# Decoder block with product-key experts: shorter run of paired picks, and two gate weight pieces loaded and summed early

## The chip, the cores and the metric

The kernel runs on all 8 cores of one Trainium2 chip. Each core computes one block of 128 tokens of the output and none talks to another. The metric is device time in microseconds (us) of the slowest core. An engine is named as in the profile: PE is TensorE, DVE VectorE, ACT ScalarE, POOL GpSimd, SP SyncE. SPq and POOLq are the DMA queues that SP and POOL issue to.

## The reference

```python
mod = silu(c) @ w_ada + b_ada                     # six rows of 1024: shift1, scale1, gate1, shift2, scale2, gate2
h = x * (1 + scale1) + shift1
mix = concat(window_attention(h @ w_in), causal_pools(h @ w_in)) @ w_out
x = layer_norm(ALPHA * x + (1 + gate1) * mix)
h2 = x * (1 + scale2) + shift2
q = h2 @ w_pq                                     # 8 heads, two halves of 128
s1, s2 = q[..., 0, :] @ k1.T, q[..., 1, :] @ k2.T # 128 keys each
# per head: top 16 of s1 and of s2, top 16 of their sums -> 16 expert numbers e and softmax gates g
hid = einsum('td,tkd->tk', h2, u[e])              # 128 experts per token, rows of 1024
y = einsum('tk,tkd->td', gelu(hid) * g, v[e])
out = layer_norm(ALPHA * x + (1 + gate2) * y)
```

All data are float32. Each token has 8 x 16 = 128 experts of its own, each with a row of u and a row of v.

## The kernel before

**Stages.** The first 110 us load weights, form the modulation rows, do attention and pooling, and end in h2. Then come the query products (`queries(h)`, L764, eight of them), the routing on VectorE (`route_keys`, `route_picks`, `share`), and a long loop over 128 picks. A pick k is one expert for each of the 128 tokens: GpSimd gathers a row of u beside a row of v for each token (`gather_pick`, L418, 1 MB), VectorE multiplies u by h2 and sums (`hidden(k)`, L1199), ScalarE makes the GELU (L524), the weight and a diagonal matrix of the weights (`weights(k)`, L441), and TensorE multiplies the diagonal by v and adds it up in PSUM.

**Pairs and single picks.** Up to pick PAIRED = 120 the picks go two at a time: `add_pair` (L794) uses 64x64 diagonals of two picks side by side, with 16 records of matmul for the two, and adds into banks 4 to 7. From there on each pick goes alone: `add_half` (L779), a 128x128 diagonal and 4 records of matmul per pick, into banks 2 and 3. After single pick FOLD_AT = PAIRED + 4, `fold_pairs` (L804, 8 records) adds the pairs' banks to banks 2 and 3. For that ScalarE copies the banks to `paired` (the tile is named score) after the weights of pick PAIRED + 1. The last two picks are interleaved by halves, and `z` at L1290 takes half 0 as soon as it is done, then half 1.

**The ring.** The rows gathered go to 15 slots of 1 MB. ORDER (`ring_order`) is the list of turns: picks, 8 UP turns (rows of u of 16 common keys, issued at L397), 8 DOWN turns (their rows of v, `add_hot`, L903, after picks 103, 105, ..., 117) and 4 MOD turns. Turn t uses slot t % 15, and from turn 15 on it waits until TensorE has released turn t - 15 (`slot_free`). The first 15 turns wait for whatever lay in the slot before (`slot_of`): the input and output weights, w_ada pieces, or query weights, the latter by `q_done`.

**The second gate.** gate2 = silu(c) @ w_ada[GATE2] + bias is done on TensorE in 4 pieces of 1 MB (2 chunks of 128 rows each). A piece takes a turn of the ring after picks 59, 65, 71 and 77 (MOD_AFTER). SP issues its load at L347 once the slot is free, `add_modulation` (L914) does 8 records of matmul into banks 0 and 1, and after the fourth a bias row is added (L622). ScalarE copies the result to `gate` at pick GATE_AT = 80. The first gate and the other modulations are instead summed on VectorE, chunk by chunk (`sum_chunks`, L1012).

**The spread.** After picks 58 to 89, VectorE builds one-hot rows (L1220) and TensorE turns them into weights of the common keys (`spread`, L890, 8 records a call, two calls ahead of each pair). When the last is done, VectorE finishes `hot_weight` and `rows_to_load` (L1238, L1243), which the DOWN gathers wait for.

**Order around the query weights.** SP issues its loads in one fixed order: ..., SHIFT2 pieces, the 8 query weight loads (L343, 1 MB each), the four gate pieces (L347), the output. VectorE, after h2, does `route(0)`, `route_keys(1)`, `share(0)`, then `hidden(k)` for all k with `route_picks(1)` after k = 3 and `share(1)` (L1188) after k = 5. TensorE does the eight queries, with four pairs after query 7, then walks ORDER.

## Time and profile before

| what | value |
|---|---|
| median of 3 runs | 550.16 us (546.25 to 552.73) |
| the profiled execution, its own time | 550.78 us |
| its span, first to last instruction of the slowest core (core 6) | 549.0 us |
| spans of the 8 cores | 525.4 to 549.0 us |
| PE, DVE, ACT, POOL busy (core 6) | 439.0, 352.3, 172.2, 206.0 us |
| moved by DMA on core 6 | 167.99 MB, mean 306 GB/s |

The page and, where no core is named, all rows are of core 6. An engine's busy time is no bound by itself: the kernel has stages with different limits. Times of rows are microseconds from the start of the span. A "granted clock" is a share of TensorE's full 2.4 GHz; 0.50 is its lower level of 1.2 GHz, and a value between is either a mean over both levels or a level that the chip granted.

### The profile page before, as it was taken

The numbers are of one execution on the slowest core, as the hardware profiler recorded it, in microseconds if no ns is written. First come the engines' busy times: TensorE is split into PE (matmuls) and PEld (weight loads), VectorE is DVE, ScalarE is ACT, GpSimd is POOL, SyncE is SP. The second block draws the span as 40 slices with busy tenths as digits, with TensorE's granted clock in tenths as the row PEclk, the third lists the DMA queues.
The fourth block names the chain that finished last, engine by engine and source line by source line (L and its number), as shares of the span: only waits on it lengthen the run. The fifth ranks groups of instructions, "written<-read, shape, count | busy, mean of one in ns | idle before, by whom it ended". The sixth has DMA issues, their size and how long they took to land.

```text
span 549.0 us, 6943 instructions; the slowest of 8 cores (525.4 to 549.0 us)
## 1 busy us (share of the span) xinstructions
PE 439.0 (80%) x2347; PEld 241.9 (44%) x2347; DVE 352.3 (64%) x1030; ACT 172.2 (31%) x515; POOL 206.0 (38%) x184
## 2 busy tenths in 40 slices
PE   2559988959867786886746578999999979998692
PEld 0346553459845444554431134564646523332230
DVE  6750868857669884958598865764626593332355
ACT  1100270001163456534442622321222263231250
POOL 6000000211637466354423452332324587786001
PEclk9999998969999999899887687656566778879797
DMA  8999999997999999999999999998776899999961
GB/s 249 340 330 336 343 342 341 335 337 232 343 320 337 334 322 319 318 348 331 341 329 316 339 337 336 342 319 267 238 234 192 264 322 315 323 332 333 325 239 38
DMA packets 30530, 167.99 MB, mean 306 GB/s; under 512 B 7802, under 2 KB 8186, under 8 KB 12975
## 3 DMA queue, kind: packets, MB, share of 16 engines
q0 software_dynamic: 23280, 121.73, 67.1%
q1 hardware_dynamic: 7056, 45.70, 24.3%
q8 instruction: 18, 0.29, 0.2%
q10 hardware_dynamic: 160, 0.13, 0.1%
q14 instruction: 16, 0.13, 0.1%
HBM read 196.31 MB, written 0.52 MB: 359 GB/s over the span
## 4 chain that ended last, share of the span: by engine, by line
PE 44%; DMA 29%; issue 10%; DVE 10%; ACT 4%; POOL 1%; POOLq 0%; SPq 0%; DVEq 0%; another core or an unknown queue 0%; ACTq 0%
PE ps L794 15%; DMA w_in_then_mix_then_wpq<-in_uv_dram,expert_u 10%; DMA w_ada_pieces<-in_w_ada_dram 8%; PE ps L890 7%; PE ps L764 6%; DMA w_in_then_mix_then_wpq<-in_uv_dram,mixed_expert_u 6%; DMA w_out_then_wpq<-in_uv_dram,mixed_expert_u 5%; PE ps L665 3%; PE ps L721 3%; PE ps L914 3%; PE ps L903 2%; DVE w_in_then_mix_then_wpq L1199 1%; PE ps L856 1%; DVE early L1012 1%; ACT diag L441 1%
## 5 line engine op out<-in xcount | busy, mean ns | idle before, releaser
L524 ACT ACTIVATE act_u<-hid 128x1 f32<-128x1 f32 x128 | 25.6, 200 | 170.1 <-DVE w_in_then_mix_then_wpq L1199 69.2
L794 PE MATMUL ps<-w_in_then_mix_then_wpq,diag 64*64 64x512 f32 x304 | 58.6, 793 | 21.2 <-ACT diag L441 21.2
L794 PE MATMUL ps<-w_ada_pieces,diag 64*64 64x512 f32 x264 | 59.7, 761 | 14.5 <-ACT diag L441 14.5
L794 PE MATMUL ps<-w_out_then_wpq,diag 64*64 64x512 f32 x240 | 55.5, 733 | 8.4 <-ACT diag L441 8.3
L890 PEld LDWEIGHTS ps<-early 128*128 128x128 f32 x256 | 43.1, 261 | 19.8 <-issue 18.0
L418 POOL DMA_INDIRECT w_ada_pieces<-in_uv_dram,expert_u x26 | 28.8, 1107 | 47.2 <-DVE expert_u L1177 22.3
L1012 DVE SCALAR_TENSOR_TENSOR early<-w_ada_pieces,c_act,early 128x1024 f32<-128x1024 f32 x33 | 43.0, 1303 | 4.8 <-DMA w_ada_pieces<-in_w_ada_dram 3.6
L397 POOL DMA_INDIRECT w_out_then_wpq<-in_uv_dram,up_u x8 | 9.2, 1152 | 97.2 <-DVE hot_row L1092 95.1
L890 PE MATMUL ps<-early 128*128 128x16 f32 x256 | 44.2, 318 | 0.4 <-issue 0.4
L1199 DVE SCALAR_TENSOR_TENSOR w_ada_pieces<-w_ada_pieces,h 128x1024 f32<-128x1024 f32 x26 | 31.5, 1224 | 18.3 <-DMA w_ada_pieces<-in_uv_dram,expert_u 17.4
L1220 DVE TENSOR_TENSOR early<-mix_const,iota_row 128x512 f32<-128x512 f32 x32 | 22.1, 689 | 32.4 <-PE ps L890 32.4
L418 POOL DMA_INDIRECT w_in_then_mix_then_wpq<-in_uv_dram,expert_u x24 | 26.4, 1101 | 36.2 <-PE ps L794 24.2
L1199 DVE SCALAR_TENSOR_TENSOR w_in_then_mix_then_wpq<-w_in_then_mix_then_wpq,h 128x1024 f32<-128x1024 f32 x25 | 30.1, 1222 | 14.0 <-DMA w_in_then_mix_then_wpq<-in_uv_dram,expert_u 12.0
L441 ACT ACTIVATE early<-ps 128x1024 f32<-128x1024 f32 x21 | 21.5, 1023 | 54.4 <-PE ps L856 36.7
L418 POOL DMA_INDIRECT w_in_then_mix_then_wpq<-in_uv_dram,mixed_expert_u x16 | 23.5, 1467 | 28.8 <-PE ps L794 21.7
L794 PEld LDWEIGHTS ps<-w_in_then_mix_then_wpq,diag 64*64 64x64 f32 x304 | 14.0, 164 | 43.3 <-ACT diag L441 27.2
L665 PE MATMUL ps<-w_in_then_mix_then_wpq,early 128*128 128x512 f32 (+1 forms) x80 | 30.9, 548 | 0.7 <-DVE early L1027 0.7
L866 PE MATMUL ps<-h2T,early 128*128 128x128 f32 x256 | 31.0, 275 | 0.0
L794 PEld LDWEIGHTS ps<-w_ada_pieces,diag 64*64 64x64 f32 x264 | 14.4, 158 | 37.3 <-ACT diag L441 20.2
L866 PEld LDWEIGHTS ps<-h2T,early 128*128 128x128 f32 x256 | 29.8, 192 | 0.0
L1199 DVE SCALAR_TENSOR_TENSOR w_out_then_wpq<-w_out_then_wpq,early 128x1024 f32<-128x1024 f32 x15 | 18.3, 1221 | 17.4 <-DMA w_out_then_wpq<-in_uv_dram,mixed_expert_u 17.4
L418 POOL DMA_INDIRECT w_out_then_wpq<-in_uv_dram,expert_u x17 | 21.0, 1236 | 22.5 <-PE ps L794 14.0
(250 smaller groups left out, 885.6 us busy)
## 6 DMA issues: line engine op xcount, KB each, us to landing
w_ada_pieces<-in_w_ada_dram SPq DMA_DIRECT2D x22, 1024.0 KB, 10.7
w_in_then_mix_then_wpq<-in_w_pq_dram SPq DMA_DIRECT2D x5, 1024.0 KB, 21.7
w_out_then_wpq<-in_w_out_dram SPq DMA_DIRECT2D x2, 2048.0 KB, 31.8
w_in_then_mix_then_wpq<-in_w_qkv_dram SPq DMA_DIRECT2D x4, 768.0 KB, 17.1
w_ada_pieces<-in_w_pq_dram SPq DMA_DIRECT2D x3, 1024.0 KB, 8.5
w_in_then_mix_then_wpq<-in_w_pin_dram SPq DMA_DIRECT2D x1, 2048.0 KB, 25.2
early<-in_xT_dram SPq DMA_DIRECT2D x1, 1024.0 KB, 12.7
w_out_then_wpq<-in_w_ada_dram SPq DMA_DIRECT2D x1, 1024.0 KB, 11.2
```

What stands on the lines that cost most here:

```text
L418: pool.indirect_dma_start(slots[slot], None, d["uv"], bass.IndirectOffsetOnAxis(ap=index, axis=0), bounds_check=KEYS * KEYS - 1, oob_is_er ...
L441: copy = lambda dst, src, scale=1.0: nc.scalar.activation(dst, src, ACT.Copy, scale=scale)
L524: nc.scalar.activation(act_u[:, k:k + 1], hid[:, k:k + 1], ACT.Gelu).then_inc(gelu_done, 1)
L665: last = mm(bank(b)[:, 0:width], hT[:, j, block_of * P:(block_of + 1) * P], w[:, j, src:src + width], start=(j == 0), stop=(j == DC - 1))
L721: last = mm(bank(half), mixT[:, j, :], w_out[:, j, half * NB:(half + 1) * NB], start=(start and j == js[0]), stop=(not start and j == js[-1]))
L764: last = mm(bank(2 + e)[:, a * P:(a + 1) * P], wpq[h][:, j, a * HALF_Q:(a + 1) * HALF_Q], h2T[:, j, :], start=(j == 0), stop=(j == DC - 1))
L794: last = mm(bank(4 + 2 * r + half)[cols, :], tile_diag[rows_r, (k + c) % 8, :], slot[rows_r, D + half * NB:D + (half + 1) * NB], start=(k ...
L866: last = mm(bank(2 + c // 4 % 2)[:, (c % 4) * P:(c % 4 + 1) * P], uT[:, c % 2, j, :], h2T[:, j, :], start=(j == 0), stop=(j == DC - 1))
L890: last = mm(bank(2 + g % 2)[:, (t % GROUP) * HOT:(t % GROUP + 1) * HOT], one_row[:, b % ROW_BUFS, t % BATCH, :], one_col[:, g % 2, t % GRO ...
L1012: last = V.scalar_tensor_tensor(acc, chunk, c_j, acc, ALU.mult, ALU.add)
L1199: V.scalar_tensor_tensor(u, u, 1.0, h2_orders[order_of(k)], ALU.mult, ALU.mult, accum_out=hid[:, k:k + 1]).then_inc(hid_ready, 1)
L1220: V.tensor_tensor(one_row[:, b % ROW_BUFS, :, :], by_pick[:, 0, ts].unsqueeze(2).to_broadcast(shape), iota_row[:, :].unsqueeze(1).to_broad ...
```

## The change

PAIRED goes from 120 to 116, so FOLD_AT goes from 124 to 120: picks 116 to 119 become single picks. As the 64-wide diagonals of the last pairs and the 128-wide ones of the single picks share the tile `diag`, picks 116 and 117 wait for picks 113 and 115 (`behind`).

Gate pieces 0 and 1 leave the ring: SP loads them right after the query weights, into `out_slot[0]` and `out_slot[1]`, and VectorE sums their 4 chunks into `gate` between `share(0)` and the first `hidden`. TensorE adds that sum over the partitions by one product with ones (2 matmuls, 4 records), ahead of the two pieces that are left, which follow picks 65 and 71; GATE_AT becomes 74. The order of the slots changes so that `out_slot[0]` and `out_slot[1]` are used at turns 7 and 10, which wait for VectorE's sums (`gate_part`).

```diff
--- before.py
+++ after.py
@@ -70,7 +70,7 @@
 
 
 TILE = P // 2
-PAIRED = 120
+PAIRED = 116
 FOLD_AT = PAIRED + 4
 
 
@@ -82,7 +82,8 @@
 UP, PICK, DOWN, MOD = "up", "pick", "down", "modulation"
 UP_AFTER = (7, 7, 13, 19, 23, 29, 33, 39)
 DOWN_AFTER = tuple(k | 1 for k in range(103, 103 + 2 * HOT_SLOTS, 2))
-MOD_AFTER = (59, 65, 71, 77)
+EARLY_MODS = 2
+MOD_AFTER = (65, 71)
 GATE_AT = MOD_AFTER[-1] + 3
 EARLY_ROUTES, SECOND_ROUTE = 2, 3
 ROUTE_AFTER = dict(zip(range(EARLY_ROUTES, PEER_HEADS), (8, 16, 24, 32, 40, 48)))
@@ -200,7 +201,7 @@
         out_slot = [wout[:, n * SLOT:(n + 1) * SLOT] for n in range(4)]
         ada_slot = [wada[:, n, :, :].rearrange("p j n -> p (j n)") for n in range(PIECES)]
         wpq = [s.rearrange("p (j n) -> p j n", j=DC) for s in (*ada_slot[0:3], *in_slot)]
-        slots = [ada_slot[3], early[:, 3 * SLOT:4 * SLOT], *out_slot[0:2], spare[:, :], *ada_slot[0:3], *out_slot[2:4], *in_slot]
+        slots = [ada_slot[3], early[:, 3 * SLOT:4 * SLOT], spare[:, :], *ada_slot[0:3], in_slot[0], out_slot[0], *out_slot[2:4], out_slot[1], *in_slot[1:5]]
         hot_w = early[:, 0:HOT * P].rearrange("p (c t) -> p c t", c=HOT)
         uT = early[:, HOT * P:HOT * P + 2 * D].rearrange("p (b j e) -> p b j e", b=2, j=DC)
 
@@ -296,6 +297,7 @@
         order_ready, h2_turn_done, h2_moved = sem("order_ready"), sem("h2_turn_done"), sem("h2_moved")
         index_turned, index_moved, index_ready = sem("index_turned"), sem("index_moved"), sem("index_ready")
         gates_turned, gates_moved = sem("gates_turned"), sem("gates_moved")
+        gate_part = sem("gate_part")
         gate2_in = [sem(f"gate2_in{n}") for n in range(PIECES)]
         slot_free, out_ready = sem("slot_free"), sem("out_ready")
         square_ready, norms_done, rank_ready, hot_keys_done, up_ready = sem("square_ready"), sem("norms_done"), sem("rank_ready"), sem("hot_keys_done"), sem("up_ready")
@@ -341,10 +343,12 @@
                 elif h == 3:
                     sp.wait_ge(out_done, 1)
                 sp.dma_start(wpq[h], d["w_pq"][h]).then_inc(wpq_in[h], 16)
-            for n in range(PIECES):
-                turn = TURN[MOD, n]
+            for n in range(EARLY_MODS):
+                sp.dma_start(out_slot[n].rearrange("p (j n) -> p j n", j=PIECE_J), d["w_ada"][GATE2, n]).then_inc(gate2_in[n], 16)
+            for n in range(len(MOD_AFTER)):
+                turn, piece = TURN[MOD, n], EARLY_MODS + n
                 sp.wait_ge(slot_free, turn - RING + 1)
-                sp.dma_start(slots[turn % RING].rearrange("p (j n) -> p j n", j=PIECE_J), d["w_ada"][GATE2, n]).then_inc(gate2_in[n], 16)
+                sp.dma_start(slots[turn % RING].rearrange("p (j n) -> p j n", j=PIECE_J), d["w_ada"][GATE2, piece]).then_inc(gate2_in[piece], 16)
             for n, cols in enumerate(OUT_PARTS):
                 sp.wait_ge(out_ready, n + 1)
                 sp.dma_start(d["out"][:, cols], z[:, cols]).then_inc(out_stored, 16)
@@ -379,12 +383,14 @@
                     pool.wait_ge(ada_by_pe, pieces_used(SHIFT2, PIECES - 1))
                 elif turn == 1:
                     pool.wait_ge(x1_ready, 1)
-                elif turn in (2, 3, 8, 9):
+                elif turn == 2:
+                    pool.wait_ge(spare_clear, 1)
+                elif turn < 7:
+                    pool.wait_ge(q_done, turn - 2)
+                elif turn in (7, 10):
+                    pool.wait_ge(gate_part, 1 + turn // 10)
+                elif turn in (8, 9):
                     pool.wait_ge(out_done, 1)
-                elif turn == 4:
-                    pool.wait_ge(spare_clear, 1)
-                elif turn < 8:
-                    pool.wait_ge(q_done, turn - 4)
                 elif turn < RING:
                     pool.wait_ge(q_done, turn - 6)
                 else:
@@ -530,7 +536,7 @@
                 gate_k = (mixed_gates if order_of(k) else gates)[:, k:k + 1]
                 copy(weight[:, k:k + 1], act_u[:, k:k + 1], gate_k).then_inc(weight_ready, 1)
                 act.wait_ge(weight_ready, k + 1)
-                behind = 8 if k < PAIRED else 4
+                behind = 8 if k < PAIRED else 3 - (k - PAIRED) if k < PAIRED + 2 else 4
                 if k >= behind:
                     act.wait_ge(slot_free, TURN[PICK, k - behind] + 1)
                 if k < PAIRED:
@@ -906,15 +912,19 @@
             def add_modulation(n):
 
                 turn = TURN[MOD, n]
+                piece = EARLY_MODS + n
                 if n == 0:
                     pe.wait_ge(by_pick_taken, 1)
-                pe.wait_ge(gate2_in[n], 16)
+                    pe.wait_ge(gate_part, EARLY_MODS)
+                    for half in range(2):
+                        mm(bank(half), ones[:, :], gate[:, half * NB:(half + 1) * NB], start=True, stop=False)
+                pe.wait_ge(gate2_in[piece], 16)
                 for j in range(PIECE_J):
                     for half in range(2):
-                        last = mm(bank(half), c_rep[:, n * PIECE_J + j, :], slots[turn % RING][:, j * D + half * NB:j * D + (half + 1) * NB],
-                                  start=(n == 0 and j == 0), stop=False)
+                        last = mm(bank(half), c_rep[:, piece * PIECE_J + j, :], slots[turn % RING][:, j * D + half * NB:j * D + (half + 1) * NB],
+                                  start=False, stop=False)
                 last.then_inc(slot_free, 1)
-                if n == PIECES - 1:
+                if n == len(MOD_AFTER) - 1:
                     bias_row(0, 0, ROW[GATE2], False)
                     bias_row(0, 1, ROW[GATE2], False).then_inc(gate_done, 1)
 
@@ -1251,6 +1261,22 @@
             route(0)
             route_keys(1)
             share(0)
+            for n in range(EARLY_MODS):
+                dve.wait_ge(gate2_in[n], 16)
+                for j in range(PIECE_J):
+                    chunk, c_j = out_slot[n][:, j * D:(j + 1) * D], c_act[:, n * PIECE_J + j:n * PIECE_J + j + 1]
+                    if n == 0 and j == 0:
+                        last = V.tensor_scalar(gate[:, :], chunk, c_j, None, ALU.mult)
+                    else:
+                        if j:
+                            chain.wait()
+                        else:
+                            dve.wait_ge(gate_part, n)
+                        last = V.scalar_tensor_tensor(gate[:, :], chunk, c_j, gate[:, :], ALU.mult, ALU.add)
+                    if j == PIECE_J - 1:
+                        last.then_inc(gate_part, 1)
+                    else:
+                        chain.step(last)
             dve.wait_ge(h2_ready, 1)
             for k in range(STEPS):
                 hidden(k)
```

## Rows read from the trace of the kernel before

**Rows 1.** The page's 40 slices of the span (13.7 us each): DMA rate
```profile
GB/s 249 340 330 336 343 342 341 335 337 232 343 320 337 334 322 319 318 348 331 341 329 316 339 337 336 342 319 267 238 234 192 264 322 315 323 332 333 325 239 38
```

**Rows 2.** Spans and granted clocks of the cores
```profile
core 1: 543.4 us, clock 0.812
...
core 6: 549.0 us, clock 0.852
```

**Rows 3.** The chain that ended last, core 6, two of its pieces: start, us, what
```profile
304.06 33.51 DMA w_in_then_mix_then_wpq<-in_uv_dram,expert_u
...
479.06 19.71 DMA w_in_then_mix_then_wpq<-in_uv_dram,expert_u
```

**Rows 4.** Stretches of core 6: engines busy (records), granted clock, DMA share, rate
```profile
132.00:134.00 2.00, 2.00 (x20) 2.00 (x19) 1.93 (x19) 0.77 (x2) 0.12 (x1) 1.00 0.09 37
134.00:136.00 2.00, 2.00 (x20) 2.00 (x19) 1.97 (x21) 0.00 (x0) 1.69 (x2) 1.00 0.45 66
...
304.00:340.00 36.00, 26.40 (x163) 12.50 (x167) 24.43 (x48) 14.83 (x50) 16.59 (x13) 0.80 0.99 337
...
380.00:405.00 25.00, 25.00 (x104) 13.36 (x104) 13.14 (x21) 4.23 (x15) 8.12 (x8) 0.60 0.77 247
405.00:435.00 30.00, 30.00 (x173) 17.56 (x172) 17.63 (x29) 10.22 (x34) 13.26 (x11) 0.67 0.68 217
435.00:475.00 40.00, 37.20 (x191) 12.60 (x191) 23.66 (x38) 15.40 (x52) 30.19 (x24) 0.79 0.99 319
```

**Rows 5.** GpSimd and VectorE where the picks begin: start, us, [idle before <- releaser]
```profile
133.88 1.05 POOL L418 DMA_INDIRECT w_ada_pieces<-in_uv_dram,expert_u  x1 [22.33 <-DVE expert_u L1177]
...
139.92 1.22 DVE L1199 SCALAR_TENSOR_TENSOR w_ada_pieces<-w_ada_pieces,h 128x1024 f32<-128x1024 f32 x1
...
162.54 0.17 DVE L1188 RECIPROCAL soft_sum<-soft_sum 128x1 f32<-128x1 f32 x1 [4.67 <-ACT soft L519]
```

**Rows 6.** The page's groups: VectorE's sum of one chunk, 33 of them
```profile
L1012 DVE SCALAR_TENSOR_TENSOR early<-w_ada_pieces,c_act,early 128x1024 f32<-128x1024 f32 x33 | 43.0, 1303 | 4.8 <-DMA w_ada_pieces<-in_w_ada_dram 3.6
```

**Rows 7.** The page's DMA issues: a gate piece, loaded while picks are gathered
```profile
w_out_then_wpq<-in_w_ada_dram SPq DMA_DIRECT2D x1, 1024.0 KB, 11.2
```

**Rows 8.** SP's issues of the first three gate pieces
```profile
292.52 0.33 SPq L347 DMA_DIRECT2D w_out_then_wpq<-in_w_ada_dram  x1
314.48 13.29 SPq L347 DMA_DIRECT2D w_ada_pieces<-in_w_ada_dram  x2
```

**Rows 9.** TensorE: the first and last gate piece, a pair, the bias (start, us)
```profile
327.30 4.11 PE L914 MATMUL ps<-w_out_then_wpq,c_rep 128*128 128x512 f32 x8
...
339.82 3.69 PE L794 MATMUL ps<-w_in_then_mix_then_wpq,diag 64*64 64x512 f32 x16 [2.21 <-ACT diag L441]
...
398.85 4.86 PE L914 MATMUL ps<-w_in_then_mix_then_wpq,c_rep 128*128 128x512 f32 x8
403.64 2.39 PE L622 MATMUL ps<-rows,pick_row 8*128 8x512 f32 x4
```

**Rows 10.** Core 6, the end of the picks
```profile
501.03 1.95 PE L794 MATMUL ps<-w_in_then_mix_then_wpq,diag 64*64 64x512 f32 x16 [1.38 <-ACT diag L441]
...
531.66 1.94 PE L804 MATMUL ps<-score,ident_tile 128*64 128x512 f32 x8
533.53 5.42 PE L779 MATMUL ps<-w_in_then_mix_then_wpq,diag 128*128 128x512 f32 x12
534.79 0.40 ACT L441 ACTIVATE diag<-const,weight 128x128 f32<-128x128 f32 x1
537.37 0.69 DVE L1290 SCALAR_TENSOR_TENSOR z<-gate,ps 128x512 f32<-128x512 f32 x1 [3.17 <-PE ps L779]
```

**Rows 11.** Core 1: a stretch (columns as in rows 4), a pair, two single picks
```profile
470.00:505.00 35.00, 35.00 (x115) 11.72 (x117) 10.39 (x19) 8.52 (x28) 18.12 (x17) 0.78 0.98 330
...
497.23 2.34 PE L794 MATMUL ps<-w_in_then_mix_then_wpq,diag 64*64 64x512 f32 x16
...
520.53 4.47 PE L779 MATMUL ps<-w_out_then_wpq,diag 128*128 128x512 f32 x8
```

## The prediction

> **What bounds the kernel now.** Look at the DMA rate first [rows 1]: it lies near 330 GB/s almost throughout, with two gaps: the tenth slice (232 GB/s, 123 to 137 us) and slices 28 to 32 (down to 192 GB/s, 370 to 440 us). Then the cores [rows 2]: the slowest is core 6, and core 1 is 5.6 us shorter. Then the chain of waits [rows 3]: gathers stand in it that land 33.5 and 19.7 us behind their issue, so a long queue of transfers is in front of them. Then the stretches [rows 4]. From 304 to 340 us DMA is full and TensorE 26.4 of 36 us busy. From 380 to 435 us TensorE is busy all the time and DMA at 0.77 and 0.68. From 435 us DMA is full again. So core 6 has three parts: bound by DMA up to about 340 us, by TensorE up to about 437 us (pairs, spread and gate pieces at a granted clock of 0.60 to 0.67), by DMA up to the last gathers. The end is a short tail. The border at 340 us can be read: the pair at 339.82 us is the last that TensorE waits for, 2.21 us [rows 9], and its data landed at 304.06 + 33.51 = 337.6 us [rows 3].
>
> **The first gap.** From 132 to 136 us the rate is 37 and 66 GB/s [rows 4]: the query weights are in, and the first gather of a pick is issued only at 133.88 us, as VectorE's routing ends [rows 5]. Against 330 GB/s that loses (293 + 264) / 330 x 2 = 3.4 us of transfer. A gate piece is 1.05 MB, 3.2 us at 330 GB/s.
>
> **The change, part by part.** Sums are against the profiled execution: span 549.0 us, own time 550.78, 1.8 us around the span. The median shown is 550.16, 0.6 us below; a saving is taken to be the same for both.
>
> *Two pieces loaded early.* Two pieces take 6.4 us of transfer from about 132 us on; 3.4 of them fill the gap, and 3.0 push the gathers. Until pick 62's data (337.6 us) the ring loses one load: three pieces had been issued by then (292.52, and two in the 13.29 us from 314.48 [rows 8]), and now two, at about the latter times. Net for the start of TensorE's part: +6.4 - 3.4 - 3.2 = -0.2 us. If the pieces did not fill the gap at all, it would be +3.2 us; if the ring's earlier release by one turn brought its load forward fully, -3.4 us. I take -0.2, as full queues on both sides of the gap make this simple counting of bytes.
>
> *VectorE's sums.* Four operations like L1012, 1.30 us each [rows 6]: 5.2 us, ahead of the first hidden, which started at 139.92 us [rows 5]. The pieces should be in by 132 + 6.4 = 138.4 us, or some us later with gathers beside them, so VectorE goes on at about 145. Its cover: before, it waited 4.67 us for ScalarE's softmax at 162.54 us [rows 5], and between the first hiddens it waited for gathers that are now partly in. The four hiddens, the second routing and two more hiddens together hold some 14 us of work, so VectorE is not late at 162.54 unless the sums end after 148.5. Cost 0. If that cover is gone, GpSimd still has 13 picks it may issue without a release, 13 x 3.2 = 41 us of transfers from 134 us on, so DMA can't run dry before 175 us. Bounds: 0, and +2 us if part of such a delay outlives the queue.
>
> The Trainium skill (DMA: Bandwidth & Descriptors, section on queues, rings and completion order) says that each DMA engine takes turns between the queue rows that have work, a packet at a time. The trace agrees that a piece on SP's queue has its own turn: it landed in 11.2 us while gathers ahead of it in time took over 30 [rows 7, 3]. By that rule the second early piece could take up to 11.2 us from the first gather's issue, land at 145 and hold VectorE to 148: still within the cover.
>
> *Queues and waits.* SP issues the two loads behind the query weights without a wait, and its next wait is for the ring as before. GpSimd's pick 7 and pick 8 now wait for the sums, at about 142.5 and 145 us; they are behind seven and eight other issues of some 1.3 us each from 133.88 on [rows 5], so they come due at about 143 and 144. What is behind them on GpSimd are gathers with over 15 us of queue in front (8 x 3.2 us issued in 10). TensorE's new wait for the sums is 180 us behind them. Cost 0; an issue late by 1 us would be hidden.
>
> *TensorE's part.* Before, 16 matmuls in four pieces; now 8, and 2 with ones. The piece after pick 59 (4.11 us at 327.30) lay where TensorE waited for data anyway [rows 9]: worth 0. In the TensorE-bound part three pieces become two: -4.9 us (4.86 to 5.04 us each, the last one shown). The product with ones has 4 records, like the bias's 2.39 us [rows 9]: +2.4 us. Net -2.5 us. The lower end is -6.6 (the piece after pick 59 counts as well, if TensorE held the start after all), the upper 0 (DMA holds this part too, as it nearly does before 340 us [rows 4]). ScalarE's wait for the gate moves from pick 80 to 74 with the last piece; it had ScalarE's lead over TensorE as cover and has it still: 0. DMA carries one piece less here, in the gap: 0. The transfers behind 437 us are the same, full from there on, so -2.7 us is passed on to the end of the gathers.
>
> *The end of the picks.* A pair is 1.95 us [rows 10]; a single pick is 5.42 / 3 = 1.81 us. Four singles for two pairs: 7.2 - 3.9 = +3.3 us of TensorE. On core 6 TensorE waits for diagonals here (1.38 us before the pair at 501.03), so most of it lies beside gathers. Fold: 1.94 us at 531.66, then three single picks from 533.53, while the last diagonal was there at 535.2 [rows 10]. With the fold done after pick 120, TensorE is up with the diagonals: the first half of pick 127 ends at 535.2 + 0.9 = 536.1 instead of some 537.2. Two halves of 0.9 us are all that is left behind the last diagonal. That is -1.1 us at best; a stretch at the lower level in front (a pair then takes 3.69 us [rows 9]) uses it up: 0. The far end is rival B. I take -0.5. ScalarE's two copies of the banks, some 2 us, move from pick 121 to pick 117, between arrivals: 0. Picks 116 and 117 wait for releases that are two or more picks old: 0.
>
> Sum: -0.2 + 0 - 2.5 - 0.5 = -3.2 us: 547.6 in the profiled execution's terms, and 550.2 - 3.2 = **547.0 us** against the median.
>
> **A bound by the other cores.** Core 1 (543.4 us) shows the other side of the single picks. TensorE is busy 35.00 of 35.00 us from 470 on, at a granted clock of 0.78 [rows 11]; its pair takes 2.34 us, its single 4.47 / 2 = 2.24. Four singles for two pairs: +4.3 us, less some 0.9 us of waits that they fill, +3.4. Its gathers come 3.4 us earlier at most (the gap). So core 1 stays at about 543.4. Core 6 goes to 549.0 - 3.2 = 545.8 and is still the slowest.
>
> **The rivals.**
>
> *A, faster: TensorE's slow part on core 6 loses more.* Fewer matmuls let TensorE catch up with the gathers sooner, and the part has no floor but the DMA. For it: the end of -6.6 us, and the room in slices 28 to 32. Against: the granted clock there, 0.60 to 0.67, is not shown to depend on the gate pieces. Core 6 can then fall to core 1's 543.4, not below: 545.2, or 544.6 against the median. At the best it is 3 us below that, if core 1's tail gets its waits back.
>
> *B, slower: the tail becomes TensorE's.* Place: picks 116 to 127. Price: at the lower level a pair takes 3.69 us and a single 1.81 x 3.69 / 1.95 = 3.4, so four singles for two pairs are +6.2 us; with -2.7 from the parts before, +3.5: 554.3, or 553.7 against the median. It decides once TensorE has no wait left from pick 116 on. For: core 1 is there already, at a milder price. Against: core 6 had waits before its last pairs and 1.8-us singles.
>
> *C, it doesn't do what it says: the early pieces only push the gathers.* If they land behind the first gathers, or VectorE starts late, the gap remains: +3.2 - 2.5 - 0.5 = +0.2 us, 550.4 against the median. For: a piece loaded beside gathers took 11.2 us [rows 7]. Against: SP's loads follow the query weights without a wait, and the gap is nearly empty for 4 us.
>
> **How the numbers follow.** Forecast 0.48, A 0.22, B 0.15, C 0.15. About 1%, 5.5 us, is what a measurement of this kernel can tell from no change: faster means below 544.7, slower above 555.7. A lies at the border (0.6 of it faster), and the forecast's own spread adds 0.12: 0.25. B goes over 555.7 if the start slips too: with C's half, 0.08. The range, 542.0 to 554.0, holds A with its best case and B; the forecast's own is 545 to 549.
>
> **What would show it.** Right: a rate near 330 GB/s between 132 and 136 us; four VectorE sums from about 140 us and the wait before L1188 shorter or gone; L914 with 16 records in all; the TensorE-bound part ending 2 to 4 us earlier on a core with such clocks; L804 ahead of seven single picks; core 1 and its like not shorter than 542. Wrong: the sums start later than 145 us, DMA below 0.95 between 140 and 300 us, or a slowest core whose TensorE is busy without a wait from pick 116 to the end. As the slowest core depends on granted clocks, another core may be it; then the tail's term counts more.

## The result, and the profile after

The changed kernel takes 543.19 us (median of 4 runs, 542.85 to 546.87), the kernel before beside it 548.88 (4 runs). The medians are 5.7 us apart; the ratio is 0.9872, 95% interval 0.9826 to 0.9919: some 7 us faster, where 3.2 were forecast. The chip has a second, slower state in some executions, and the ratios here leave those out, so they are not the ratios of the medians. 543.2 lies inside the range and the direction was right, but a change beyond 1% to the faster side had been given a chance of only 0.25: the size was missed.

The page of after, whose slowest core is core 6 again: the span, its DMA rate in 40 slices, and the DMA issues of the two early pieces (count, KB each, us from issue to landing).

```profile
span 541.5 us, 6892 instructions; the slowest of 8 cores (530.1 to 541.5 us)
...
GB/s 220 329 330 333 331 335 332 320 311 286 339 338 333 321 317 298 321 327 335 320 332 333 328 339 332 333 336 318 333 335 329 332 330 324 320 340 330 295 74 39
...
w_out_then_wpq<-in_w_ada_dram SPq DMA_DIRECT2D x2, 1024.0 KB, 40.9
```

Against [rows 1] both gaps are smaller: the tenth slice has 286 GB/s instead of 232, and the hollow of slices 28 to 32 is gone. Stretches of core 6 after (columns as in rows 4):

```profile
132.00:134.00 2.00, 2.00 (x20) 2.00 (x20) 1.86 (x15) 0.38 (x1) 0.00 (x0) 1.00 1.05 315
134.00:136.00 2.00, 2.00 (x21) 2.00 (x20) 1.86 (x11) 0.00 (x0) 0.00 (x0) 1.00 1.00 262
136.00:138.00 2.00, 2.00 (x21) 2.00 (x20) 1.93 (x19) 0.77 (x2) 0.28 (x1) 1.00 1.00 375
...
380.00:405.00 25.00, 25.00 (x202) 15.09 (x205) 22.71 (x37) 8.76 (x33) 12.52 (x11) 0.94 0.99 333
405.00:435.00 30.00, 20.43 (x140) 7.64 (x132) 19.74 (x31) 10.08 (x37) 20.15 (x16) 0.82 0.99 332
435.00:475.00 40.00, 31.91 (x133) 9.55 (x126) 13.56 (x22) 10.81 (x36) 24.02 (x23) 0.75 1.00 323
```

From 132 to 136 us, where [rows 4] have 37 and 66 GB/s, DMA now moves 315 and 262. From 380 to 435 us, where [rows 4] have TensorE without a pause at a clock of 0.60 and 0.67 and DMA at 0.77 and 0.68, DMA is now full. So core 6 has no TensorE-bound part in this execution. That invites the reading that the saved matmuls did it; other cores and the experiments say otherwise.

VectorE's new sums on core 6, and the later steps that were to cover them:

```profile
148.20 0.75 DVE L1269 TENSOR_SCALAR gate<-w_out_then_wpq,c_act 128x1024 f32<-128x1024 f32 x1 [4.35 <-DMA w_out_then_wpq<-in_w_ada_dram]
148.99 1.28 DVE L1275 SCALAR_TENSOR_TENSOR gate<-w_out_then_wpq,c_act,gate 128x1024 f32<-128x1024 f32 x1
153.78 2.60 DVE L1275 SCALAR_TENSOR_TENSOR gate<-w_out_then_wpq,c_act,gate 128x1024 f32<-128x1024 f32 x2 [3.51 <-DMA w_out_then_wpq<-in_w_ada_dram]
156.30 1.22 DVE L1209 SCALAR_TENSOR_TENSOR w_ada_pieces<-w_ada_pieces,h 128x1024 f32<-128x1024 f32 x1
...
169.90 0.16 DVE L1198 RECIPROCAL soft_sum<-soft_sum 128x1 f32<-128x1 f32 x1
```

The sums wait 4.35 and 3.51 us for their pieces and end at 156.3 us. The wait of 4.67 us before the reciprocal [rows 5] is gone, and the reciprocal comes at 169.90 instead of 162.54 us.

TensorE on core 6: the product with ones, the two pieces that are left, and the end of the picks.

```profile
356.10 1.98 PE L920 MATMUL ps<-gate,ones 128*128 128x512 f32 x4
357.92 3.60 PE L924 MATMUL ps<-w_in_then_mix_then_wpq,c_rep 128*128 128x512 f32 x8
...
372.55 3.70 PE L924 MATMUL ps<-w_in_then_mix_then_wpq,c_rep 128*128 128x512 f32 x8
...
517.08 1.94 PE L810 MATMUL ps<-score,ident_tile 128*64 128x512 f32 x8
518.95 3.70 PE L785 MATMUL ps<-w_ada_pieces,diag 128*128 128x512 f32 x8
522.48 1.88 PE L785 MATMUL ps<-w_in_then_mix_then_wpq,diag 128*128 128x512 f32 x4
524.20 7.29 PE L785 MATMUL ps<-w_out_then_wpq,diag 128*128 128x512 f32 x16
```

The fold starts at 517.08 us, 9.3 us ahead of the last product of VectorE, and seven single picks (28 records) follow. The end on VectorE, core 6:

```profile
526.37 1.22 DVE L1209 SCALAR_TENSOR_TENSOR w_out_then_wpq<-w_out_then_wpq,h 128x1024 f32<-128x1024 f32 x1
...
529.91 0.69 DVE L1316 SCALAR_TENSOR_TENSOR z<-gate,ps 128x512 f32<-128x512 f32 x1 [2.31 <-PE ps L785]
```

From the last pick's product to the first step of z it is 529.91 - 526.37 = 3.54 us, and 3.54 or 3.55 on seven of the eight cores (4.44 on core 2); before it was 7.5, 7.4, 4.8, 4.4, 5.3, 4.7, 4.4 and 4.1 us on cores 0 to 7.

**All cores, not one.** The gap as transfer lost, over ten stretches of 2 us from 126 to 146 us, is the sum of (330 - rate) / 330 x 2 us. Worked out from each core's stretches:

```
core            0    1    2    3    4    5    6    7   mean
before        4.7  4.9  1.7  4.8  5.6  0.7  2.8  5.7    3.9
after         0.9  0.7  1.1  0.8  0.9  0.4 -0.1  0.6    0.7
```

The forecast read it on core 6 alone. Core 3 of before from 340 to 440 us (columns as in rows 4); cores 2, 4 and 5 are like it:

```profile
340.00:440.00 100.00, 85.46 (x556) 44.30 (x549) 73.73 (x118) 34.19 (x120) 56.39 (x45) 0.86 0.99 332
```

and core 6 of before, the same stretch:

```profile
340.00:440.00 100.00, 100.00 (x476) 53.91 (x475) 59.31 (x95) 24.59 (x85) 35.74 (x31) 0.63 0.81 267
```

TensorE has room on core 3, at a clock of 0.86, and DMA has none. Cores 0 and 1 are nearer to the limit (TensorE 94.46 and 92.10 of 100 us busy at 0.80 and 0.76), still with DMA at 0.99 and 0.96; core 7 is a milder core 6 (96.35 us, 0.68, 0.90). From 140 to 505 us before's DMA share is 0.98 or 0.99 on cores 0 to 5, and 0.94 and 0.96 on cores 6 and 7; after, it is 0.97 to 0.99 on all eight. On most cores the kernel is thus bound by DMA for 365 us. What the forecast took for its second part belongs to two cores of one execution, and such a part also comes with both pieces early. Core 2 of after, and core 1 of e12 below, from 380 to 435 us:

```profile
380.00:435.00 55.00, 51.22 (x311) 29.20 (x315) 40.21 (x66) 18.90 (x67) 28.03 (x22) 0.71 0.88 276
...
380.00:435.00 55.00, 55.00 (x269) 31.93 (x267) 30.85 (x50) 15.28 (x52) 19.65 (x17) 0.58 0.71 232
```

The clock is low in each of these stretches (0.71 and 0.58), with the change as without it.

### The profile page after: what moved, and what is told of

Same layout as the page of the kernel before. It is cut to its first block, busy times and chain, and to the rows that moved or that the text cites. A ratio compares the mean times of both kernels' runs of the same rounds, so it can differ in the third digit from the quotient of the medians.

```text
span 541.5 us, 6892 instructions; the slowest of 8 cores (530.1 to 541.5 us)
## 1 busy us (share of the span) xinstructions
PE 407.4 (75%) x2319; PEld 223.9 (41%) x2319; DVE 356.9 (66%) x1034; ACT 172.5 (32%) x515; POOL 200.2 (37%) x184
## 4 chain that ended last, share of the span: by engine, by line
DMA 55%; PE 17%; DVE 14%; issue 9%; POOL 2%; ACT 1%; SPq 1%; POOLq 0%; DVEq 0%
DMA w_in_then_mix_then_wpq<-in_uv_dram,mixed_expert_u 12%; DMA w_out_then_wpq<-in_uv_dram,mixed_expert_u 11%; DMA w_ada_pieces<-in_w_ada_dram 10%; DMA w_out_then_wpq<-in_w_ada_dram 8%; PE ps L800 7%; DMA w_in_then_mix_then_wpq<-in_uv_dram,expert_u 6%; DMA w_out_then_wpq<-in_uv_dram,expert_u 6%; PE ps L671 4%; DMA w_ada_pieces<-in_uv_dram,expert_u 4%; DVE early L1022 2%; DVE z L1183 2%; PE ps L896 2%; DVE w_in_then_mix_then_wpq L1209 2%; PE ps L924 1%; DVE w_ada_pieces L1209 1%
## 5 line engine op out<-in xcount | busy, mean ns | idle before, releaser
L800 PE MATMUL ps<-w_in_then_mix_then_wpq,diag 64*64 64x512 f32 x296 | 66.2, 776 | 25.8 <-ACT diag L447 25.8
L800 PE MATMUL ps<-w_ada_pieces,diag 64*64 64x512 f32 x264 | 56.2, 714 | 19.0 <-ACT diag L447 19.0
L800 PE MATMUL ps<-w_out_then_wpq,diag 64*64 64x512 f32 x240 | 47.6, 720 | 15.7 <-ACT diag L447 15.7
L1209 DVE SCALAR_TENSOR_TENSOR w_ada_pieces<-w_ada_pieces,h 128x1024 f32<-128x1024 f32 x24 | 29.3, 1226 | 17.2 <-DMA w_ada_pieces<-in_uv_dram,expert_u 17.2
L424 POOL DMA_INDIRECT w_in_then_mix_then_wpq<-in_uv_dram,expert_u x26 | 31.4, 1209 | 22.0 <-PE ps L800 9.4
L896 PEld LDWEIGHTS ps<-early 128*128 128x128 f32 x256 | 30.6, 195 | 14.8 <-DVE early L1230 7.6
L800 PEld LDWEIGHTS ps<-w_in_then_mix_then_wpq,diag 64*64 64x64 f32 x296 | 15.9, 164 | 49.5 <-ACT diag L447 34.1
L1209 DVE SCALAR_TENSOR_TENSOR w_out_then_wpq<-w_out_then_wpq,h 128x1024 f32<-128x1024 f32 x19 | 23.1, 1227 | 16.1 <-DMA w_out_then_wpq<-in_uv_dram,expert_u 16.1
L896 PE MATMUL ps<-early 128*128 128x16 f32 x256 | 32.2, 266 | 0.3 <-DVE early L1230 0.3
L1183 DVE SCALAR_TENSOR_TENSOR z<-const,pos_f,cand_e 128x61 f32<-128x61 f32 x128 | 27.5, 278 | 0.3
## 6 DMA issues: line engine op xcount, KB each, us to landing
w_out_then_wpq<-in_w_ada_dram SPq DMA_DIRECT2D x2, 1024.0 KB, 40.9
w_in_then_mix_then_wpq<-in_w_ada_dram SPq DMA_DIRECT2D x2, 1024.0 KB, 10.8
```

The lines of the kernel that those rows point to most:

```text
L424: pool.indirect_dma_start(slots[slot], None, d["uv"], bass.IndirectOffsetOnAxis(ap=index, axis=0), bounds_check=KEYS * KEYS - 1, oob_is_er ...
L800: last = mm(bank(4 + 2 * r + half)[cols, :], tile_diag[rows_r, (k + c) % 8, :], slot[rows_r, D + half * NB:D + (half + 1) * NB], start=(k ...
L896: last = mm(bank(2 + g % 2)[:, (t % GROUP) * HOT:(t % GROUP + 1) * HOT], one_row[:, b % ROW_BUFS, t % BATCH, :], one_col[:, g % 2, t % GRO ...
L1183: last = V.scalar_tensor_tensor(picked[:, k, :], count, pos_f[:, k:k + 1], cand_e[:, :], ALU.is_equal, ALU.mult, accum_out=expert_f[:, h, ...
L1209: V.scalar_tensor_tensor(u, u, 1.0, h2_orders[order_of(k)], ALU.mult, ALU.mult, accum_out=hid[:, k:k + 1]).then_inc(hid_ready, 1)
```

## The experiments

**How they are compared.** The ratio is of the times, and so of the slowest core. Beside it stands a steadier measure, called the mean of the cores here: for each core, all executions in which its granted clock was 0.88 or higher, this kernel's mean less before's on the same chip, averaged over the eight cores; the interval resamples the executions.

Theory T, formed from the traces: DMA is the bound from 140 to 505 us, so the transfer that fills the gap comes off the end in full. A term of 1 us for the earlier fold was added after e1, whose expectation under T was no gain (-1 to +2 us). Rivals: fewer matmuls; VectorE's hold taking part of the gain; the order of slots; later, that a piece in the ring costs more than its bytes.

**One half of the change at a time.** e1_pairs_only is before with the later half of the change:

```diff
-PAIRED = 120
+PAIRED = 116
-                behind = 8 if k < PAIRED else 4
+                behind = 8 if k < PAIRED else 3 - (k - PAIRED) if k < PAIRED + 2 else 4
```

> The kernel before with only the pairs ended at 116 and folded at 120; the gate as before. Theory T (the gain is the gap in the DMA stream, filled by the two early pieces): within 0.3% of the kernel before, -1 to +2 us, as 3.3 us of extra TensorE work lies beside gathers on most cores and costs 3 us on a core like core 1. Rival P (the earlier fold brings a good part of the 7 us): 2 to 4 us shorter than before. Rival B of the prediction (tail becomes TensorE's): 3 to 4 us longer.

e2_early_only is after with these lines as before. e12_early_again is the same on another chip.

> The changed kernel with pairs to 120 and the fold at 124, as before: only the gate pieces are moved. Theory T: all or nearly all of the gain is here, 5 to 7 us below the kernel before (ratio 0.987 to 0.991). Rival P: 2 to 4 us below. Together with the pairs-only kernel the two parts should add up to the 0.987 of the whole.

> The kernel with only the early pieces, pairs to 120 and fold at 124, beside the changed kernel on one chip. From the first look the early pieces alone gave 0.988 and the pairs alone 0.997. Expected: 1 us longer than the changed kernel (0.2%), 0.988 to 0.992 to the kernel before.

Measured: e1 0.9966 (0.9924 to 1.0008), mean of the cores -1.0 us (-1.8 to -0.3). e2 0.9881 (0.9837 to 0.9925), -4.5 us (-5.3 to -3.7); e12 0.9799 (0.9693 to 0.9905), -4.2 (-5.0 to -3.4). The early pieces carry most of the gain, the fold about 1 us; -1.0 and -4.5 add up to nearly the -5.6 and -5.8 of the whole change (below). On the slowest core e2 is in the 5 to 7 us that were expected, on the mean of the cores it is less.

**TensorE's matmuls.** e3_matmuls_back gives the changed kernel back the records that it saved; e4_fewer_matmuls takes them from before, its loads left in place, so that the second gate lacks six of the eight products of pieces 0 and 1.

In e3, ahead of the product with ones:

```diff
+                    for extra in range(6):
+                        mm(bank(extra % 2), ones[:, :], gate[:, (extra % 2) * NB:(extra % 2 + 1) * NB], start=True, stop=True)
```

In e4, in `add_modulation` of before:

```diff
-                for j in range(PIECE_J):
-                    for half in range(2):
+                for j in range(PIECE_J if n >= 2 else 1):
+                    for half in range(2) if n >= 2 else (n,):
```

> The changed kernel with 6 matmuls of 128x512 more on TensorE ahead of the ones product after pick 65 (overwritten, output the same), which gives back the 6 that the change removed; loads stay early. Theory T: the gain stays, within 1.5 us of the changed kernel, since DMA is full throughout and TensorE has waits in that part. Rival M (the gain comes from matmuls taken out of the part that TensorE bounds): 4 to 7 us longer than the changed kernel, near the kernel before.

> The kernel before with the loads of all four gate pieces where they were, but 10 matmuls for them instead of 16 (the second gate lacks 6 of the 8 products of its pieces 0 and 1): TensorE's relief of the change without its early loads. Theory T: 0 to 2.5 us below the kernel before; the DMA gap at 132 us stays. Rival M: 4 to 7 us below.

Measured: e3 0.9907 (0.9871 to 0.9944), mean of the cores -4.4 us (-5.3 to -3.5); e4 1.0028 (0.9995 to 1.0061), +0.4 us (-0.3 to +1.0). Taking the matmuls away without the loads gains nothing. Core 6 of e4 from 340 to 440 us:

```profile
340.00:440.00 100.00, 93.47 (x509) 52.39 (x508) 64.75 (x105) 27.32 (x96) 41.08 (x35) 0.71 0.93 309
```

It has a mild TensorE-bound part (clock 0.71, DMA 0.93) although its matmuls are fewer: so that part is not brought on by the gate's matmuls alone. e3 is about 1 us behind the changed kernel, which was measured on other chips; 1 us is inside the intervals. Both kernels ran on a chip where no core had a mean clock below 0.86, so what the matmuls are worth on a slow-clocked core is not tested.

**The dose.** e5_one_early loads only piece 0 early.

```diff
-EARLY_MODS = 2
-MOD_AFTER = (65, 71)
+EARLY_MODS = 1
+MOD_AFTER = (65, 71, 77)
```

> The changed kernel with one gate piece early instead of two; three pieces in the ring, after picks 65, 71 and 77. Theory T (gap of 3.4 to 6 us per core, filled by bytes): one piece fills 3.2 us of it, so 1 to 3 us longer than the changed kernel, 3 to 5 us below the kernel before, and on the cores with late routing the DMA rate between the last query weight and the first gather still falls. Rival V (VectorE's hold, which is shorter here, costs much of what the gap gives): equal to the changed kernel or shorter.

Measured: 0.9937 (0.9904 to 0.997), mean of the cores -4.4 us (-5.1 to -3.7). The ratio is half of the whole change's; the mean of the cores is three quarters of it (1.2 to 1.4 us behind, as T had expected: 1 to 3). Its gap is 0.7 us, as after's: one piece (3.2 us) already fills most of 3.9. By T it is -3.2 - 1.0 = -4.2, which the mean of the cores meets. A second piece adds only what is left of the gap.

**The gap filled with bytes that nobody needs.** e7_free_loads is before with two loads more behind the query weights, and with the changed kernel's order of slots; all four pieces stay in the ring.

```diff
+            for n in range(2):
+                sp.dma_start(out_slot[n].rearrange("p (j n) -> p j n", j=PIECE_J), d["w_ada"][GATE2, n]).then_inc(extra_in[n], 16)
...
+                elif turn in (7, 10):
+                    pool.wait_ge(extra_in[turn // 10], 16)
```

> The kernel before with two more loads of 1 MB behind the query weights (gate pieces 0 and 1 once more, used by nothing) and the order of slots of the changed kernel; all four pieces still go through the ring. 2.1 MB more, 6.4 us at 330 GB/s. Theory T: 0 to 2.5 us longer than the kernel before, since most of the two loads lies in the gap. Rival (a load costs its transfer time wherever it stands): 6 us longer.

Measured: 1.008 (1.0048 to 1.0111), +4.4 us, between the two expectations; mean of the cores +3.3 us (2.8 to 3.8). Its gap is 0.6 us, so 3.9 - 0.6 = 3.3 of the 6.4 us are free and 3.1 are paid. The gap is smaller than T's expectation took it to be; its kind is right. The changed order of slots is in this kernel too, and T, which counts nothing for it, is met to 0.2 us.

**VectorE's hold.** e6_no_sums drops the four sums (the second gate lacks pieces 0 and 1); GpSimd then waits for the loads. e9_loads_ahead issues the two loads before query weight 3 and puts the first sum ahead of `route(0)`, the second behind `share(0)`.

In e6, in place of VectorE's loop over the two pieces:

```diff
+            V.tensor_scalar(gate[:, :], x[:, :], 0.0, None, ALU.mult).then_inc(gate_part, 2)
```

In e9, in SP's loop over the query weights:

```diff
                     sp.wait_ge(out_done, 1)
+                    for n in range(EARLY_MODS):
+                        sp.dma_start(out_slot[n].rearrange("p (j n) -> p j n", j=PIECE_J), d["w_ada"][GATE2, n]).then_inc(gate2_in[n], 16)
```

> The changed kernel without VectorE's four sums of the early pieces (left out: the second gate lacks pieces 0 and 1); the loads and TensorE's work stay, VectorE no longer waits for the loads. In the profiled run of the changed kernel VectorE stood 4.35 and 3.51 us for them and was done at 156.4 us. Theory T: within 1 us of the changed kernel, the hold is hidden by the queue of gathers and by ScalarE's softmax. Rival V: 2 to 4 us shorter than the changed kernel.

> The changed kernel with the two early loads put ahead of the query weights of head 3, and VectorE's sum of piece 0 ahead of the first routing. The bytes ahead of the first gather are the same, so DMA stays full; the loads should be in by about 125 us and VectorE's sums done by about 146 us instead of 156. Theory T: equal to the changed kernel within 1.5 us, as VectorE's hold was hidden. If the hold cost something after all: 2 to 4 us shorter. If the query weights now come late (heads 6 and 7 beside gathers): longer, TensorE's queries waiting.

Measured: e6 0.9889 (0.9842 to 0.9936), mean of the cores -5.6 us (-6.5 to -4.8); e9 0.9795 (0.9722 to 0.9868), -5.2 (-6.3 to -4.0). Neither beats the changed kernel. On e9's eight cores the first hidden starts at 143.9 to 148.2 us, where after has 151.4 to 157.6, and yet the mean of the cores is no better than that of e11, the changed kernel on the same chip (+0.4 us, -0.8 to +1.7). So VectorE's later start costs nothing that can be seen. Why removing the sums gains little, is to be seen on VectorE of e6, core 6, where no sums are in the way (start, us, what, [idle before]):

```profile
149.36 1.23 DVE L1209 SCALAR_TENSOR_TENSOR w_ada_pieces<-w_ada_pieces,h 128x1024 f32<-128x1024 f32 x1 [5.19 <-DMA w_ada_pieces<-in_uv_dram,expert_u]
...
168.06 0.16 DVE L1198 RECIPROCAL soft_sum<-soft_sum 128x1 f32<-128x1 f32 x1
```

The first hidden waits for its gather until 149.36 us, behind the same two pieces, and the reciprocal comes at 168.06, only 1.8 us ahead of the changed kernel's 169.90.

**When to fold.** e8_fold_late is after with `FOLD_AT = PAIRED + 8`; e10_pairs_to_112 is after with `PAIRED = 112` and the old `behind`.

> The changed kernel with the fold after pick 124 instead of 120, pairs still ending at 116. If the early fold is worth its 1.1 us at the end: 1 to 2 us longer than the changed kernel, with a wait of VectorE ahead of the last sum of 3 us or more instead of 2.3. If it is worth nothing: the same as the changed kernel.

> The changed kernel with pairs ended at 112 and folded at 116. The fold is out of the tail already, so only 3.3 us of TensorE work are added: 0 to +1 us against the changed kernel, the time from the last pick's product to VectorE's first sum of z still 3.5 us; if TensorE is close to its limit at the end, up to 3 us more.

Measured: e8 0.9929 (0.9903 to 0.9955), mean of the cores -4.3 us (-4.9 to -3.8); e10 0.9846 (0.9768 to 0.9925), -6.6 (-8.4 to -5.9). The late fold gives back about 1.3 us of the 5.7, inside the 1 to 2 us that were expected; but the 5.7 is from other chips, and the intervals touch. From the last pick's product to z it has 4.4 to 4.7 us on the eight cores, where e1, with the early fold, has 3.54 or 3.55 on all. On core 6 of e8 VectorE waits longer again:

```profile
530.65 0.69 DVE L1316 SCALAR_TENSOR_TENSOR z<-gate,ps 128x512 f32<-128x512 f32 x1 [3.47 <-PE ps L785]
```

3.47 us instead of 2.31. e8 has the same single picks, so it is the place of the fold that shortens the tail. Whether pairs should end still earlier is not settled: e10's ratio says a little worse than the changed kernel on the same chip, its mean of the cores 0.9 us better (-2.3 to 0.0).

**The changed kernel again, on two more chips** (e11, e15).

> The changed kernel itself, on the chip of the other kernels of this group, to compare with them: ratio 0.985 to 0.991 to the kernel before, from the gap in the DMA stream (3.5 us) and the earlier fold (1.1 us).

> The changed kernel itself, for a comparison on the same chip: between the 5.7 us of the first measurement and the 8 to 11 of the third chip below before. Theory (bytes): the mean of the cores 4 to 5 us below before, on the slowest core as much or a little more. Rival: the slowest core gains clearly more than the mean, again.

Measured: e11 0.9785 (0.9687 to 0.9883), e15 0.9785 (0.9689 to 0.988), both 10 to 12 us on the slowest core; mean of the cores -5.6 (-6.8 to -4.6) and -5.8 us (-7.1 to -4.7).

**Does a piece in the ring cost more than its bytes?** As the slowest core gained more than T counts, two kernels test T's central term. e13_pieces_absent is before without pieces 0 and 1 in any form (half of the second gate's sum is missing); e14_two_back_in_ring is after with the two loaded a second time in the ring, with one matmul each.

In e13 (the loops run over the two pieces that are left):

```diff
-MOD_AFTER = (59, 65, 71, 77)
+MOD_AFTER = (65, 71)
```

In e14, in `add_modulation` of after:

```diff
+                if n < 2:
...
+                    pe.wait_ge(again_in[n], 16)
+                    mm(bank(n), c_rep[:, 0, :], slots[turn % RING][:, 0:NB], start=True, stop=True).then_inc(slot_free, 1)
+                    return
```

> The kernel before with gate pieces 0 and 1 left out altogether: no loads, no turns of the ring, no matmuls; the other two follow picks 65 and 71, pairs to pick 120. The second gate lacks half of its sum. The gap at 132 us stays. Theory (the time follows the bytes): 2 x 3.2 = 6.4 us less than before on the mean of the eight cores, ratio 0.988, and about 3 us less than the early loads alone gave. Rival (a piece in the ring costs more than its bytes, because it takes a turn and a wait from the picks behind it): 8 to 10 us less, ratio 0.982 to 0.985, with the slowest core gaining most.

> The changed kernel with pieces 0 and 1 loaded a second time, as turns of the ring after picks 59 and 65 (the real two follow 71 and 77), with one matmul each that nothing uses. Theory (bytes): 6.4 us above the changed kernel on the mean of the cores, about 1.5 above before. Rival (places in the ring): 8 to 10 us above the changed kernel, 3 to 4 above before.

Measured: e13 0.9885 (0.9792 to 0.9979), mean of the cores -6.0 us (-7.8 to -5.0). e14 0.9926 (0.9877 to 0.9976), +0.9 us (0.1 to 1.8) against before, and +6.7 (5.9 to 7.9) against e15 beside it. Bytes say -6.4 and +6.4: the rival of 8 to 10 us is refuted by e14 for the mean of the cores. By the ratio, that is on the slowest core, e14 is still some 4 us faster than before although it moves more bytes; that part of the slowest core's time T doesn't explain. The main kernels, mean of the cores against what T counts from their own traces (transfer added, gap filled, 1.0 for an early fold):

```
kernel               gap   T counts                 measured
before               3.9   -                        -
changed (e11, e15)   0.0   -3.9 - 1.0 = -4.9        -5.6, -5.8
early only (e2, e12) 0.0   -3.9                     -4.5, -4.2
one early (e5)       0.7   -3.2 - 1.0 = -4.2        -4.4
no sums (e6)         0.8   -3.1 - 1.0 = -4.1        -5.6
pairs only (e1)      4.2   +0.3 - 1.0 = -0.7        -1.0
loads only (e7)      0.6   +6.4 - 3.3 = +3.1        +3.3
pieces absent (e13)  3.0   -6.4 - 0.9 = -7.3        -6.0
back in ring (e14)  -0.2   +6.4 - 4.1 - 1.0 = +1.3  +0.9
```

Each row is met to 1.5 us, with e6 and e13 the farthest. e1's row is no test of the fold's 1.0, which comes from it. Of the kernels that are not in the table, T misses e3, e4, e8 and e9 by 0.4 to 1.2 us and e10 by 2.2 (-6.6, where T counts -4.4). The misses have several possible sources that can't be told apart: the gap comes from one trace of each kernel, and where nothing fills it it was 3.0, 3.5, 3.9 and 4.2 us (e13, e4, before, e1); the intervals are about 1 us to each side; and most kernels with an early piece gain a little more than T counts. e13 would also be 1.5 to 2.4 us ahead of the changed kernel by T, and is 0.2 (-2.1 to +1.1) ahead of e15.

**What stays open.** The slowest core gained 7 us in the first measurement and 10 to 12 on two chips, the mean of the cores 5.7. Those chips often granted 0.80 to 0.87 to some cores, and on such cores the changed kernel is -7.3 us (-11.2 to -4.0) and -5.7 (-9.0 to -3.8), early only -8.1 (-11.2 to -5.5). A slow-clocked core may thus gain some 2 us more; the intervals are too wide to say so, no run isolates a cause, and which clock a core is granted can't be chosen. So the cause is shown for the mean of the cores at ordinary clocks, and some 1 us in the first measurement, and 4 to 6 us in e11 and e15, of what the slowest core gained stays open.

## Why the prediction was wrong in size

- **The gap at 132 us is filled:** right as a mechanism, and the largest term. Rates of 315 and 262 GB/s stand where 37 and 66 stood. Its size over the eight cores is 3.9 us (2.8 on core 6 by the same ten stretches, where the forecast read 3.4 from two); 0.7 of it is left in after and nothing in e11 and e15, so 3.2 to 3.9 us were filled.
- **The step that failed** is "Net for the start of TensorE's part: +6.4 - 3.4 - 3.2 = -0.2 us", and with it "core 6 has three parts". Counting only to pick 62, and then taking TensorE as the bound, credited one piece of two and wrote "DMA carries one piece less here, in the gap: 0". On six of eight cores DMA stays at 0.98 or 0.99 to 505 us, so both ring pieces count: 6.4 - 6.4 - (3.2 to 3.9) = -3.2 to -3.9. e7, e13 and e14 show it: pieces cost and save their bytes.
- **TensorE's part, -2.5 us:** not shown on cores with ordinary clocks. e4 has +0.4 us (-0.3 to +1.0); e3 leaves about 1 us, inside the intervals. The records were right (L924 has 16, the product with ones 4, at 1.98 us instead of 2.4), but they lie beside a full DMA. By luck the figures -2.5 and -0.2 partly made up for each other's error: -2.7 stands against -4.2 to -4.5 measured for the early pieces.
- **The end, -0.5 us:** the mechanism was right, and the best case, -1.1, was nearly the truth: -1.0 (e1), and about 1.3 given back by a late fold (e8). In before's trace cores 0 and 1 have 7.5 and 7.4 us from the last product to z and after's have 3.54 and 3.55, which core 6 with its 4.4 doesn't show.
- **The bound by core 1** ("stays at about 543.4") was wrong. After, core 1 has a span of 538.3 us, and from 470 to 505 us (columns as in rows 4):

```profile
470.00:505.00 35.00, 30.09 (x112) 11.00 (x112) 11.62 (x19) 10.56 (x30) 18.73 (x17) 0.95 1.00 324
```

  TensorE is busy 30.09 of 35 us at a clock of 0.95, where [rows 11] had 35.00 at 0.78. The four dearer single picks were priced at a clock that belonged to that execution, not to core 1; the gap was taken as core 6's 3.4 us, where core 1's own is 4.9; and its tail of 7.4 us was left as it was. This wrong cap held rival A's time up to 544.6, at the border of what was called faster.
- **VectorE's sums cost 0:** right in effect, wrong in time. They started at 148.20 and ended at 156.3 us, not 145 or 148, which is past the 145 us that the prediction had named as a sign of being wrong. Part of it is that the first gather itself was issued at 137.72 us, 3.8 us later than in [rows 5]; GpSimd, core 6 of after:

```profile
137.72 1.05 POOL L424 DMA_INDIRECT w_ada_pieces<-in_uv_dram,expert_u  x1 [22.18 <-DVE expert_u L1187]
```

  The Trainium skill (DMA: Bandwidth & Descriptors, queues, rings and completion order) has each DMA engine take turns between queue rows; the trace agrees that the pieces got only a share beside the gathers. They landed 10.5 and 16.1 us behind the first gather's issue, where the forecast allowed 11.2 for both. The cover named, ScalarE's softmax, was used up, and what held was the next one named: DMA had its queue of gathers, with a share of 0.98 or 0.99 from 140 to 300 us on all eight cores of after. e6 shows that the first hidden had to wait till 149.36 us anyway.
- **Rivals:** A was the right direction for a wrong reason. B did not come: the tail got shorter, and on core 6 of after TensorE still waits for diagonals between picks 116 and 120:

```profile
513.01 1.98 PE L785 MATMUL ps<-spare,diag 128*128 128x512 f32 x4 [1.14 <-ACT diag L447]
```

  C did not come: the pieces filled the gap although they landed late.

## What to carry to other kernels

Read the bound on every core before taking the slowest one's as the kernel's: a stretch with a low granted clock makes a compute-bound part of one execution that the next one doesn't have. In a stream that fills DMA for hundreds of microseconds, an idle gap of DMA in front of it is worth its own length at the end, if bytes needed later can be moved into it; a piece that is moved saves about its bytes, and on cores at ordinary clocks what it saves on the engines beside the full stream counts little. Where partial sums of two kinds are joined at the end, join them while the last transfers are still on their way.

## What was not expected of the hardware

- Two 1 MB loads on SP's queue took 40.9 us from issue to landing, the last of it beside gathers: the second landed 16.1 us after the first gather was issued. One load alone beside gathers took 11.2 us [rows 7], and the two ring pieces of after 10.8 us.
- The granted clock of one core over 100 us differs from execution to execution far more than its mean over the span: core 6 had 0.63 from 340 to 440 us before, and 0.87 after:

```profile
340.00:440.00 100.00, 84.66 (x562) 42.73 (x566) 73.61 (x117) 33.18 (x116) 54.40 (x46) 0.87 0.99 330
```

- Two chips often (in 45% and 36% of the cores' executions, against 5% and 1% on the two others) granted 0.80 to 0.87 over the whole span to cores that had 0.88 to 0.91 in other executions of the same kernel; within one core (a straight line through before's executions, each core's mean taken off), a hundredth less clock went with 1.8 us more span there, and with 0.9 to 1.1 us on the two other chips.
